# First feed-forward: the last 768 tokens of its first eight column tiles by seven products, mixed with later tiles; the table set-up in five pieces

## The diff under test

For j below 8 the plain way now covers tokens 0 to 767 only, in parts of 512 and 256 columns (`PARTS`). Tokens 768 to 1535 of these tiles take one seven-product step each. The steps of the first six of these tiles alternate with the two steps of tiles 8 to 13, the last two follow, and then come tiles 14 to 21: 36 seven-product steps where there were 28. Since a tile can now be visited for one step alone, the block sums of the next visit's weights are made during the first step of the visit before it. The table set-up is cut into five pieces, one behind each of the steps 8 to 12, with the `rs` matmul and the writing of `C` in the third and fourth of them. Modulation row 2 moves from the plain tiles to step 23, row 3 to 27 and row 4 to 31.

```diff
-FIRST7 = {0: 8, 2: 11}
+STEPS7 = {0: [step for i in range(6) for step in ((i, 1), (8 + i, 0), (8 + i, 1))] + [(6, 1), (7, 1)] + [(j, p) for j in range(14, NJ) for p in range(2)],
+          2: [(j, p) for j in range(11, NJ) for p in range(2)]}
 
 
 def steps7(L):
-    return 2 * (NJ - FIRST7[L])
+    return len(STEPS7[L])
 
 
 def group7(L, n):
 
-    return FIRST7[L] + n // 2, n % 2
-
+    return STEPS7[L][n]
+
+
+def visits7(L):
+
+    out = []
+    for j, p in STEPS7[L]:
+        if j not in out:
+            out.append(j)
+    return out
+
+
+def last_step7(L, j):
+
+    return max(n for n, (i, p) in enumerate(STEPS7[L]) if i == j)
+
+
+def next7(L, n):
+
+    out = visits7(L)
+    j = group7(L, n)[0]
+    i = out.index(j)
+    first = min(k for k, (a, p) in enumerate(STEPS7[L]) if a == j)
+    return out[i + 1] if n == first and 0 < i < len(out) - 1 else None
+
+
+def before7(L, j):
+
+    out = visits7(L)
+    i = out.index(j) - 2
+    return last_step7(L, out[i]) if i >= 0 else None
+
+
+PARTS = {0: ((0, 512), (512, 256)), 2: ((0, 512), (512, 512), (1024, 512))}
...
             on("pre", 0, i + 3)
         if 6 <= i < 10:
             on("T", 0, i + 2)
+        if i in (7, 8):
+            on("tsum", 0, 0, i - 7)
         if i == 10:
             for q in range(4):
                 on("mod", 0, 2, q)
-            on("tab")
-        if i == 12:
-            on("rs")
-        if i == 13:
-            on("ada", 2)
-    for j in range(8):
-        on("hid", 0, j, 2)
-        on("tsum", 0, j // 4, j % 4)
-        if j >= 6:
-            on("ssum", 0, j + 2)
+        if 11 <= i < 15:
+            on("tsum", 0, 1, i - 11)
+        if i == 14:
+            on("ssum", 0, 0)
+    on("tsum", 0, 0, 2)
+    on("tsum", 0, 0, 3)
+    on("ssum", 0, 8)
     for n in range(steps7(0)):
         on("seven", 0, n)
-        j, p = group7(0, n)
-        if p and j in (9, 13):
-            on("ada", 3 if j == 9 else 4)
-        if p and j in (10, 14):
-            on("mt", 3 if j == 10 else 4)
+        if n in (23, 27, 31):
+            on("ada", {23: 2, 27: 3, 31: 4}[n])
+        if n in (29, 33):
+            on("mt", 3 if n == 29 else 4)
+        if 8 <= n < 13:
+            on("tab", n - 8)
     on("last7", 0)
...
         def tsum_(p, i):
             if i == 3:
                 return hT[:, 0:4, 768 * p + 384:768 * p + 768]
-            return spare[3 * p + i][:, 0:1536].rearrange("p (k t) -> p k t", t=384)
-
-        def ssum_(j, i):
-            return spare[3 * (j % 2) + i][:, 1536:2048].rearrange("p (k n) -> p k n", n=128)
+            return spare[(1, 2, 0, 3, 4, 5)[3 * p + i]][:, 0:1536].rearrange("p (k t) -> p k t", t=384)
+
+        def ssum_(L, j, i):
+            return spare[3 * (visits7(L).index(j) % 2) + i][:, 1536:2048].rearrange("p (k n) -> p k n", n=128)
...
-            def tab():
-                b, before = banks.take(("wspT_ps",), ("wspT",))
+            def tab(i):
+                if i == 2:
+                    rs()
+                if i:
+                    return
+                b, before = banks.give(7, 1, ("wspT_ps",), ("wspT",))
                 for g in range(4):
                     for w in m.need("pe", ("ld_wsp",), ("identB",), *before):
                         pe.wait_ge(*w)
                     mm(ps[:, b, g * 128:(g + 1) * 128], wsp_n[:, g, :], identB[:], True, True, *([("wspT_ps",)] if g == 3 else []))
 
             def rs():
-                b, before = banks.take(("rs_ps",), ("C",))
+                b, before = banks.give(7, 1, ("rs_ps",), ("C",))
...
-                rhs = lambda k: hT[:, k, t * 512:(t + 1) * 512]
+                o_, w_ = PARTS[L][t]
+                rhs = lambda k: hT[:, k, o_:o_ + w_]
...
-            def tab():
+            def tab(i):
+                (tab0, lambda: None, tab2, tab3, lambda: None)[i]()
...
+            def tab2():
...
+            def tab3():
...
-            def tab():
+            def tab(i):
+                (tab0, tab1, tab2, tab3, tab4)[i]()
+
+            def tab0():
                 for w in m.need("dve", ("ld_small",), ("ld_tab",)):
                     v.wait_ge(*w)
...
                     v.scalar_tensor_tensor(out=earg[:, hs], in0=c(O_B, 128), scalar=lg[:, 4 + h:5 + h], in1=earg[:, hs], op0=ALU.mult, op1=ALU.add).then_inc(*m.up("dve_tile", ("earg", h)))
+
+            def tab2():
+                pass
+
+            def tab3():
+                rs_()
...
+            def tab4():
...
-                if p == 0 and FIRST7[L] < j < NJ - 1:
-                    ssum(L, j + 1)
+                if next7(L, n) is not None:
+                    ssum(L, next7(L, n))
```

More of the change, by code:

```diff
@@ L610, in mm, with feat @@
                     ins.then_inc(*m.up("pe_sum", *names))
-            def feat(group, b, before, wname, c0, rhs, ready, last, *names):
+            def feat(group, b, before, wname, c0, rhs, ready, last, *names, width=512):
                 for k in range(8):
@@ L618, in feat @@
                     done = [slots.free(wname)] if last and k == 7 else []
-                    mm(ps[:, b, :], w[:, k * 256 + c0:k * 256 + c0 + 128], rhs(k), k == 0, k == 7, *([group, *names] if k == 7 else []), *done)
+                    mm(ps[:, b, 0:width], w[:, k * 256 + c0:k * 256 + c0 + 128], rhs(k), k == 0, k == 7, *([group, *names] if k == 7 else []), *done)
             def toks(group, b, before, wname, cidx, last, inform):
@@ L673, in ada @@
             def ada(r):
-                b, before = banks.take(("ada_ps", r), ("adar", r)) if r in (2, 5, 6) else banks.give(7, 1, ("ada_ps", r), ("adar", r))
+                b, before = banks.take(("ada_ps", r), ("adar", r)) if r in (5, 6) else banks.give(7, 1, ("ada_ps", r), ("adar", r))
                 for k in range(8):
@@ L704, in hid @@
                 at, before = banks.give(2, 1, a, ("silu", L, j, t)) if fill else banks.take(a, ("silu", L, j, t))
-                feat(a, at, before, name, 0, rhs, ready, False)
+                feat(a, at, before, name, 0, rhs, ready, False, width=w_)
                 at, before = banks.give(3, 1, b, ("hid", L, j, t)) if fill else banks.take(b, ("hid", L, j, t))
-                feat(b, at, before, name, 128, rhs, ready, t == (1 if early and t < 2 else 2))
+                feat(b, at, before, name, 128, rhs, ready, t == (1 if early and t < 2 else 2), width=w_)
             def product(bank, before, left, right, ready, start, *names):
@@ L726, in p4 @@
                 right = tsum_(p, 2)
-                done = [slots.free(("w1", L, j))] if p else []
+                done = [slots.free(("w1", L, j))] if n == last_step7(L, j) else []
                 product(n % 3, (), half4(L, n, 1, 1), lambda k: right[:, k, :], [("c22", L, n), ("tsum", L, p, 2)], False, ("P4", L, n), *done)
@@ L732, in seven @@
                 name = ("w1", L, j)
-                S1, S2, S4 = (ssum_(j, i) for i in range(3))
+                S1, S2, S4 = (ssum_(L, j, i) for i in range(3))
                 T1, T2, T3 = tsum_(p, 0), tsum_(p, 1), tsum_(p, 3)
@@ L944, in Wo @@
                         mm(ps[:, b + half, :], ypre_[G][:, kk, tok(G, cidx)], w[:, o_:o_ + 512], kk == 0, kk == 7, *names)
-            steps = {"tab": tab, "rs": rs, "col": col, "mt": mt, "ada": ada, "T": T, "hid": hid, "seven": seven, "last7": last7, "y": y, "y3": y3, "K": K, "UB": UB, "q": q, "g": g, "kq": kq, "uf": uf, "sc": sc, "o": o, "rgT": rgT, "vs": vs, "u": u, "sp": sp, "gates": gates, "gates7": gates7, "W": Wo}
+            steps = {"tab": tab, "col": col, "mt": mt, "ada": ada, "T": T, "hid": hid, "seven": seven, "last7": last7, "y": y, "y3": y3, "K": K, "UB": UB, "q": q, "g": g, "kq": kq, "uf": uf, "sc": sc, "o": o, "rgT": rgT, "vs": vs, "u": u, "sp": sp, "gates": gates, "gates7": gates7, "W": Wo}
             def on(name, *args):
@@ L1023, in hid @@
                     a.wait_ge(*w)
-                a.activation(out=tmp3[:, i, :], in_=ps[:, banks.at(("a_ps", L, j, t)), :], func=AF.Silu).then_inc(*m.up("act_tile", ("silu", L, j, t)))
+                w_ = PARTS[L][t][1]
+                a.activation(out=tmp3[:, i, 0:w_], in_=ps[:, banks.at(("a_ps", L, j, t)), 0:w_], func=AF.Silu).then_inc(*m.up("act_tile", ("silu", L, j, t)))
             def s12(L, n):
@@ L1032, in seven @@
             def seven(L, n):
-                plain = [("hid", L, 7 if L == 0 else 3, 2), junk_by[0]] if n < 2 else []
+                plain = [("hid", L, 7, 1) if L == 0 else ("hid", L, 3, 2), junk_by[0]] if n < 2 else []
                 x, y_ = ps[:, banks.at(("X", L, n)), 0:384], ps[:, banks.at(("Y", L, n)), 0:384]
@@ L1173, in tab, with tab1 @@
                 v.tensor_copy(out=cols[:, 0:24], in_=c(O_GRET, 24)).then_inc(*m.up("dve_tile", ("cols",)))
+            def tab1():
                 for w in m.need("dve", ("lg1",)):
@@ L1300, in hid @@
                 if L == 0:
-                    frees = [("xn", 0, 11)] if j >= 8 else [("xn", 0, 7)] if j == 7 else []
+                    frees = [("xn", 0, 7)] if j == 7 else []
                 else:
```

(18 more changed lines are left out.)

## The computation

```python
def _swiglu(h, w1, w2):
    a, b = jnp.split(h @ w1, 2, axis=-1)
    return (jax.nn.silu(a) * b) @ w2

def _layer(x, mod, rope, S0f, S0b, ...):
    mo = lambda i: mod[:, i][:, None, :]          # nine rows of silu(c) @ w_ada + b_ada
    hh = _rms(x, g_norm[0]) * (1 + mo(1)) + mo(0)
    x = x + 0.5 * mo(2) * _rms(_swiglu(hh, w_ffn1_in, w_ffn1_out), g_norm[1])
    hh = _rms(x, g_norm[2]) * (1 + mo(4)) + mo(3)
    y, Sf, Sb = _mixer(hh, rope, S0f, S0b, ...)   # retention and spatial gating
    x = x + mo(5) * _rms(y, g_norm[3])
    hh = _rms(x, g_norm[4]) * (1 + mo(7)) + mo(6)
    x = x + 0.5 * mo(8) * _rms(_swiglu(hh, w_ffn2_in, w_ffn2_out), g_norm[5])
```

## The kernel as it stood

| what | value |
| --- | --- |
| time, median of 3 runs | 1238.15 us (1235.88 to 1238.9) |
| time of the profiled execution | 1235.15 us |
| its span on the slowest core | 1233.3 us |
| PE busy over the span | 1154.0 us (94%) |
| PE / DVE / ACT / POOL busy, 100 to 120 us | 19.65 / 9.99 / 8.41 / 0.61 us |
| PE / DVE / ACT / POOL busy, 160 to 180 us | 20.00 / 14.97 / 10.28 / 8.17 us |
| PE / DVE / ACT / POOL busy, 220 to 240 us | 20.00 / 15.51 / 10.05 / 7.13 us |
| share of the DMA engines, 80 to 100 and 100 to 120 us | 0.51, 0.20 |

### One profiled run, no edit

One profiled execution on the slowest core, in us unless ns is written; L12 is line 12 of the kernel. 1 busy time (PEld: TensorE's weight loads), 2 busy tenths in 40 slices (PEclk: granted clock), 3 DMA queues, 4 the chain that ended last, 5 costly groups with the idle time before them and its releaser, 6 DMA issues.

```text
span 1233.3 us, 19160 instructions; the slowest of 8 cores (1225.9 to 1233.3 us)
## 1 busy us (share of the span) xinstructions
PE 1154.0 (94%) x6497; PEld 585.8 (47%) x6497; DVE 669.9 (54%) x1185; ACT 441.3 (36%) x738; POOL 297.7 (24%) x459
## 2 busy tenths in 40 slices
PE   1599999999999979899999989899999999999997
PEld 1344566654444435445444444444444446664443
DVE  0335577752335879668656565547434357772222
ACT  2343344531324536623222363452123224451111
POOL 3310344221113033332232142322112023330000
PEclk9999999999999999999999998999999999999999
DMA  9992986843349570619978688588987493843333
GB/s 180 207 195 43 155 129 111 147 80 113 107 112 205 154 137 36 108 33 163 175 123 119 138 197 165 101 135 131 174 156 150 79 139 61 129 70 86 103 104 102
DMA packets 44015, 155.71 MB, mean 126 GB/s; under 512 B 5624, under 2 KB 5904, under 8 KB 43920
## 3 DMA queue, kind: packets, MB, share of 16 engines
q0 software_dynamic: 27312, 97.66, 50.6%
q1 hardware_dynamic: 14880, 50.53, 13.6%
q10 hardware_dynamic: 1728, 6.29, 1.3%
HBM read 226.93 MB, written 25.19 MB: 204 GB/s over the span
## 4 chain that ended last, share of the span: by engine, by line
PE 81%; DVE 7%; DMA 6%; issue 3%; ACT 2%; POOL 1%; SPq 0%; ACTq 0%; DVEq 0%; POOLq 0%
PE ps L608 79%; DMA sb_W<-w_all 3%; DMA sb_U<-x_in 2%; PE ps L694 1%; DMA sb_xb<-xs 1%; DVE sb_Sb L1408 1%; DVE sb_bn L1445 1%; ACT sb_xn L1099 1%; DVE sb_Sa L1408 1%; DVE sb_U L1436 0%; DVE sb_hT L1274 0%; DVE sb_t L1374 0%; DVE sb_t L1375 0%; ACT sb_Sfbf L1091 0%; POOL sb_rn L1623 0%
## 5 line engine op out<-in xcount | busy, mean ns | idle before, releaser
L608 PE MATMUL ps<-sb_hT,sb_W 128*128 128x512 bf16 (+1 forms) x1948 | 415.8, 366 | 14.5 <-DMA sb_W<-w_all 6.3
L608 PEld LDWEIGHTS ps<-sb_hT,sb_W 128*128 128x128 bf16 x1948 | 189.2, 99 | 209.3 <-issue 27.8
L608 PE MATMUL ps<-sb_W,sb_U 128*128 128x512 bf16 x1248 | 272.9, 379 | 0.0
L608 PEld LDWEIGHTS ps<-sb_W,sb_U 128*128 128x128 bf16 x1248 | 121.5, 98 | 144.1
L608 PE MATMUL ps<-sb_W,sb_hT 128*128 128x512 bf16 x768 | 172.7, 381 | 5.1 <-DVE sb_U L1306 5.0
L1600 POOL DMA_DIRECT2D sb_W<-w_all x186 | 103.3, 561 | 295.3 <-PE ps L608 280.0
L608 PEld LDWEIGHTS ps<-sb_W,sb_hT 128*128 128x128 bf16 x768 | 74.5, 98 | 91.2 <-issue 8.0
L608 PE MATMUL ps<-sb_U,sb_W 128*128 128x512 bf16 (+1 forms) x512 | 112.0, 369 | 0.6 <-DVE sb_W L1497 0.6
L1017 ACT ACTIVATE sb_junk<-ps 128x1024 bf16<-128x1024 f32 x35 | 35.8, 1024 | 196.1 <-PE ps L608 196.1
L1292 DVE SCALAR_TENSOR_TENSOR sb_t<-ps,sb_ssq,sb_RG 128x1024 f32<-128x1024 f32 x24 | 30.8, 1284 | 123.0 <-POOL sb_ssq L1611 123.0
L1608 POOL TENSOR_SCALAR sb_ssq<-sb_ssq 128x1 f32<-128x1 f32 x72 | 18.3, 254 | 322.8 <-ACT sb_junk L1017 200.4
(11 more groups left out here) (206 smaller groups left out, 1354.4 us busy)
## 6 DMA issues: line engine op xcount, KB each, us to landing
sb_W<-w_all POOLq DMA_DIRECT2D x186, 512.0 KB, 12.2
xs<-sb_xb SPq DMA_DIRECT2D x24, 512.0 KB, 4.1
sb_xb<-xs SPq DMA_DIRECT2D x24, 512.0 KB, 5.6
sb_U<-x_in SPq DMA_DIRECT2D x12, 512.0 KB, 17.9
sb_xb<-x_in SPq DMA_DIRECT2D x12, 512.0 KB, 5.1
y_out<-sb_xb SPq DMA_DIRECT2D x11, 512.0 KB, 3.9
st_out<-sb_Sb ACTq DMA_DIRECT2D x6, 512.0 KB, 9.7
st_out<-sb_Sa ACTq DMA_DIRECT2D x5, 512.0 KB, 6.7
```

What stands on the lines that cost most here:

```text
L608: ins = pe.matmul(out, lhsT=lhsT, rhs=rhs, start=start, stop=stop, skip_group_check=again)
```

## Forecast, written ahead of the run

TensorE was taken to bound this stretch, so removed matmul time and added waits count fully: 1238.15 - 4.7 (matmuls) + 7.5 (table set-up) + 1.5 (norms and transposes) = 1242.5 us, between 1234 and 1249.

## Timing with the edit

New time over old: 1.0293, so slower.

The changed kernel takes 1275.49 us against 1238.21 us: ratio 1.0293, 95% interval 1.0262 to 1.0324. Its profiled execution has a span of 1275.0 us on the slowest core. The forecast was 1242.5 us, at most 1249.

A forecast was written before the change was run, and what follows sets the result against it.

The forecast's parts named there:

- The table pieces in the seven-product steps: Table set-up among steps with VectorE busy 15 of 20 us and products awaiting ScalarE's copies: 7.5 us added together.
- the waits behind the first, third and fourth piece: TensorE waiting in the seven-product steps for ScalarE, with its table loads and Exps: 2, 1.2 and 3 us.
- 1.3 us in all: VectorE's table work, 2.5 us in the second piece and over 4 in the fourth, under 1 us free: 1.3 us more.
- The norms beside half-size plain tiles: Norms and transposes of the last tokens beside half-size matmuls of 1.75 us: about 1.5 us added.
- The saving: Each of eight changed tiles takes 9.75 us instead of 10.35: 4.7 us saved, the most to win.
- The case for a faster kernel: Three result banks let TensorE run on while pieces drain, nearly no wait added: 1233.5 us; faster by over 0.3%: 0.17.

## Looking back

### Why the prediction was wrong

The direction, slower, was right; the size was 4.3 us forecast against 37.3 measured.

**The main cause, the schedule of the weight loads, was not in the sum at all.** The forecast counted matmuls, the tables and the norms, and took weights to be there without giving a reason. With the one-step tiles placed first and the modulation rows put back at their earlier steps, 28 of the 37 us are gone (ratio to the kernel before 1.0065 in place of 1.0293). About 23 of them are weights that came late, and these have two sources in the same ring of 12 slots, which is refilled strictly in order.

- *The modulation rows at steps 23, 27 and 31: 16 us.* Row 4 held four slots until step 31, and four tiles of the second matrix could not be loaded sooner. TensorE stood still for 11.7 us (median of the cores) in its first pass through that matrix. With the one-step tiles already placed first, moving the rows back to steps 13 and 19 and to the plain tiles took the ratio to the kernel before from 1.0208 to 1.0065, and the stretch from last step to first transpose from 58.0 us to the 42.2 us of the kernel before. The rows were not put back with the alternating order kept, so that their share there is not measured by itself; the waits are of the same size in both orders (11.7 and 10.8 us). An estimated 4 to 5 of these 16 us are not waiting but a halved clock: the granted clock fell while TensorE waited, and came back some 14 us later, behind the last wait (stretches of 5 us of the changed kernel: PE busy, clock, DMA share, GB/s):

```profile
300.00:305.00 5.00, 4.51 (x21) 1.00 1.03 230
305.00:310.00 5.00, 1.02 (x4) 0.82 1.05 204
310.00:315.00 5.00, 1.85 (x4) 0.50 1.01 224
315.00:320.00 5.00, 2.21 (x7) 0.50 0.86 208
320.00:325.00 5.00, 5.00 (x21) 0.81 0.00 0
```

  0.50 is 1.2 GHz, 1.00 is 2.4 GHz. The Trainium skill, "TensorE: Matmul & The Clock Gate", section "What's actually happening", names these as the clock's two levels, the lower one for an idle engine; these rows agree.
- *The alternation of one-step tiles with later tiles: 11 us, of which about 7 are late weights.* A tile below 8 keeps its slot until its seven-product step. In the alternating order those steps came at 0, 3, 6, ... 15, 18 and 19, so the in-order loads could refill one slot every third step: six tiles were issued from 100 to 210 us, and from 100 to 220 us DMA ran at a share of 0.12 to 0.33. The next 28 followed in one burst from 213 to 300 us at a share of 1.0, and steps 24 and 28 waited for tiles of this burst: 31.0 us for steps 23 to 28, where the order with the one-step tiles first takes 25.0. That order alone took the ratio from 1.0293 to 1.0208. The other 4 us are no weights: the table pieces stretch the alternating steps more (45.7 us against 41.7 for steps 8 to 15), for the reason given below.

**The table pieces in the seven-product steps were put at 7.5 us.** In the steps they cost 13.4 us: steps 8 to 15 took 45.7 us, and 32.3 with the set-up put back among the plain tiles. The net is less, 6.8 us, since the set-up now also costs 6 us beside plain tiles, where it had cost 0.4 before the change. TensorE waited there 3.5 us for a copy that stood behind the set-up on ScalarE; that it is the plain tiles of only 256 columns that leave too little time for it was not tested by itself. That the net lies near the 7.5 us of the forecast is luck. The estimate for ScalarE's table loads was fair: the waits behind the first, third and fourth piece were forecast at 2, 1.2 and 3 us, and are 1.9, 0.3 and 2.3 us on the slowest core. What was mis-sized was VectorE. The forecast gave it 1.3 us in all; its second and fifth piece held TensorE up for 3.86 and 1.54 us, and the second lasted 5.0 us where the forecast had 2.5. The first and second piece (PE timeline of the changed kernel):

```profile
148.95 0.81 PE L641 MATMUL ps<-sb_Sa,sb_t 128*128 128x384 bf16 x4 [1.18 <-ACT sb_tmp L1083]
...
151.16 0.81 PE L641 MATMUL ps<-sb_hT,sb_RA 128*128 128x384 bf16 x4 [0.75 <-ACT sb_Sfbf L1088]
...
159.09 1.44 PE L641 MATMUL ps<-sb_U,sb_W 128*128 128x384 bf16 x4 [3.86 <-DVE sb_Sfbf L1400]
160.32 1.48 PE L641 MATMUL ps<-sb_hT,sb_U 128*128 128x384 bf16 x4
```

The last row shows a second price: four matmuls of 384 columns took 1.48 us where they take 0.81, at a granted clock of 0.51 from 160 to 165 us. And in the alternating order VectorE's tiny operations lie beside GpSimd's block sums, where they took far longer than alone:

```profile
153.19 1.39 POOL L1723 TENSOR_TENSOR sb_W<-sb_W 128x512 bf16<-128x512 bf16 x1 [8.55 <-DVE sb_RB L1391]
...
153.48 1.13 DVE L1227 TENSOR_SCALAR sb_xb<-sb_xb 128x8 f32<-128x8 f32 x1
...
154.55 1.14 POOL L1726 TENSOR_TENSOR sb_U<-sb_W,sb_Sa 128x512 bf16<-128x512 bf16 x1
...
154.72 1.00 DVE L1234 TENSOR_SCALAR sb_xb<-sb_xb 128x4 f32<-128x4 f32 x1
```

With the one-step tiles placed first, no block sum lies beside this piece. The same two operations then took

```profile
154.37 0.16 DVE L1227 TENSOR_SCALAR sb_xb<-sb_xb 128x8 f32<-128x8 f32 x1
...
154.64 0.23 DVE L1234 TENSOR_SCALAR sb_xb<-sb_xb 128x4 f32<-128x4 f32 x1
```

TensorE's wait behind the piece was 1.62 us in place of 3.86, and on no core did the granted clock fall in steps 8 to 15, where it had fallen on seven of eight. The longer wait and the halved clock make up the 4 us by which the alternating order stretches these steps more: the step with this wait took 6.5 us in place of 10.7 (medians of the cores).

**The norms beside half-size plain tiles were put at 1.5 us** and cost about 5. The plain tiles lost 8 x (3.45 + 1.7) = 41.2 us of matmuls, and about 1.5 us of table and row work moved out of them; the first step should have come 42.7 us earlier than at 140.4, at 97.7 us, and came at 102.5. Between 60 us and the first step TensorE waited 3.8 us for normalised rows (median of the cores, 5.6 us on the slowest), where the kernel before has no such wait.

**The saving was put at 4.7 us, as the most there is to win.** With the one-step tiles first and the rows and the table set-up put back, eight more steps took 164.2 - 125.2 = 39.0 us against the 36.4 us that eight steps of 4.55 us make, so that 2.1 us of the 4.7 are left. This kernel, the seven products for these tiles and nothing else of the change, still takes 1.006 times the kernel before: its first step comes at 109.2 us, 10 us later than 41.2 us less of matmuls would have it, so the plain tiles lose more than the products save.

**The case for a faster kernel**, that the result banks let TensorE run on while the table pieces drain, did not hold: one of the steps beside the pieces stretched from 4.6 to 11.5 us on the slowest core.

### What to carry to other kernels

In a ring of slots refilled in order, a tile that is kept for later use blocks all that stand behind it. Before work is reordered, write down for each slot the step at which it comes free and the step at which its next tile is read, and look at the DMA share along the span: an idle stretch followed by a full one is such a hold-up. Small side work has a price that goes with its neighbours: the table set-up of this kernel cost 0.4 us beside full-size plain tiles and 6 us in the same place once some of them had half the columns, so a price read before a change need not hold behind it.

### What the runs showed of the hardware that was not expected

- A `[128x8]` operation of VectorE took 1.13 us while GpSimd ran a 128x512 bf16 operation of 1.39 us, and one of `[128x4]` 1.00 us under the next; each ended within 0.04 us of the end of GpSimd's operation. The same two took 0.16 and 0.23 us in the kernel before and in the run with the one-step tiles first, where GpSimd ran nothing beside them.
- A change of function set on ScalarE cost 1.28 us and no more in these rows of the changed kernel: the load began at 146.53, the function at 147.82 us. The Trainium skill, "ScalarE: Activation LUTs", section "What ACT_TABLE_LOAD costs", has 1283 ns for the load, as here, and adds a drain of about 1380 ns to each switch; in these rows there is none, and the measurement decides:

```profile
145.92 0.60 ACT L1010 ACTIVATE sb_wspT<-ps 128x512 bf16<-128x512 f32 x1 [1.27 <-PE ps L641]
146.53 1.28 ACT L1013 ACT_TABLE_LOAD   x1
147.82 0.21 ACT L1013 ACTIVATE sb_xb<-sb_xb 128x8 f32<-128x8 f32 x1
```
